# Branch attention of a two-block model: attended rows computed as features, from normalised exponentials that stream past stationary values

**Profiler page.** One profiled execution on the slowest core, in us unless ns is written; L12 is line 12 of the kernel. 1 busy time (PEld: TensorE's weight loads), 2 busy tenths in 40 slices (PEclk: granted clock), 3 DMA queues, 4 the chain that ended last, 5 costly groups with the idle time before them and its releaser, 6 DMA issues. The chain is left out here.

```text
span 1659.2 us, 26949 instructions
## 1 busy us (share of the span) xinstructions
PE 1618.7 (98%) x10929; PEld 1462.7 (88%) x10929; DVE 1096.2 (66%) x1546; ACT 891.0 (54%) x1401; POOL 421.0 (25%) x460
## 2 busy tenths in 40 slices
PE   8999999999999999999999999999999999999999
PEld 7867899987887889998889998999888999999997
DVE  6875665645576665655577768777646876867763
ACT  6465554434455555443456746566445684756652
POOL 2500100002341120000147802244204690214430
PEclk9999999999999999999999999999999999999999
DMA  7523376556340235665555434666546444366652
GB/s 278 174 77 102 103 206 193 185 197 213 99 135 27 77 102 171 187 185 195 174 195 165 147 134 151 185 185 190 182 153 221 159 153 130 132 203 187 191 178 76
DMA packets 287067, 265.30 MB, mean 160 GB/s; under 512 B 12256, under 2 KB 247520, under 8 KB 286944
## 3 DMA queue, kind: packets, MB, share of 16 engines
q1 hardware_dynamic: 286944, 263.59, 49.9%
HBM read 262.52 MB, written 1.05 MB: 159 GB/s over the span
## 5 line engine op out<-in xcount | busy, mean ns | idle before, releaser
L144 DVE TENSOR_TENSOR w_lo<-w_raw,w_hi 128x2048 fp32r<-128x2048 f32 (+2 forms) x244 | 565.6, 2321 | 288.6 <-ACT w_hi L143 283.5
L143 ACT ACTIVATE w_hi<-w_raw 128x2048 fp32r<-128x2048 f32 (+2 forms) x244 | 462.9, 1901 | 214.3 <-PE bank L529 125.4
L1881 PE MATMUL bank<-h_hi,w_hi 128*128 128x256 f32 x1984 | 565.3, 285 | 4.7 <-issue 1.2
L1882 PE MATMUL bank<-h_lo,w_hi 128*128 128x256 f32 x1984 | 561.2, 283 | 0.0
L1883 PE MATMUL bank<-h_hi,w_lo 128*128 128x256 f32 x1984 | 561.1, 283 | 0.0
L1881 PEld LDWEIGHTS bank<-h_hi,w_hi 128*128 128x128 f32 x1984 | 380.3, 192 | 8.2 <-issue 7.5
L1882 PEld LDWEIGHTS bank<-h_lo,w_hi 128*128 128x128 f32 x1984 | 380.5, 192 | 0.1
L1883 PEld LDWEIGHTS bank<-h_hi,w_lo 128*128 128x128 f32 x1984 | 380.4, 192 | 0.0
L456 PE MATMUL bank<-w_hi,h_hi 128*128 128x512 f32 (+1 forms) x288 | 113.5, 394 | 5.4 <-DVE w_lo L144 3.4
L2961 POOL TENSOR_TENSOR cffn_hidden<-cffn_conv 128x256 f32<-128x256 f32 x44 | 73.6, 1673 | 155.7 <-ACT cffn_conv L2992 155.7
L457 PE MATMUL bank<-w_lo,h_hi 128*128 128x512 f32 (+1 forms) x288 | 111.8, 388 | 0.0
(11 more groups left out here) (447 smaller groups left out, 2856.7 us busy)
## 6 DMA issues: line engine op xcount, KB each, us to landing
w_raw<-in_w_in SPq DMA_DIRECT2D x48, 1024.0 KB, 4.8
w_raw<-in_ffn_w_in SPq DMA_DIRECT2D x88, 512.0 KB, 4.7
w_raw<-in_w_up SPq DMA_DIRECT2D x88, 512.0 KB, 4.8
w_raw<-in_ffn_w_out SPq DMA_DIRECT2D x22, 1024.0 KB, 5.0
w_raw<-in_w_down SPq DMA_DIRECT2D x22, 1024.0 KB, 4.9
w_raw<-in_nsa_w_in SPq DMA_DIRECT2D x10, 1024.0 KB, 5.0
w_raw<-in_mem_w_kv SPq DMA_DIRECT2D x8, 1024.0 KB, 5.0
w_raw<-in_w_branch SPq DMA_DIRECT2D x8, 1024.0 KB, 4.9
```

What stands on the lines that cost most here:

```text
L143: return act.activation(hi, raw, ACT.Copy)
L144: return dve.tensor_tensor(self.lo[:, cut_slot, 0:k * n], raw, hi.bitcast(F32), ALU.subtract)
L1881: pe.matmul(out, h, hi[:, f, :], start=(f == 0), stop=False)
L1882: pe.matmul(out, h, lo[:, f, :], start=False, stop=False)
```

**Starting point.**

| | value |
|---|---|
| measured, median of 3 | 1660.45 us |
| the profiled execution | 1660.93 us, its span 1659.2 us |
| TensorE matmul busy | 1618.7 us, 98% of the span |
| VectorE busy | 1096.2 us, 66% |
| ScalarE busy | 891.0 us, 54% |
| GpSimd busy | 421.0 us, 25% |
| granted TensorE clock, mean | 0.998 |
| 893 to 960 us (pairs of the first layer): TensorE / VectorE / ScalarE / GpSimd busy | 67.0 / 50.2 / 48.3 / 48.9 us of 67 |
| VectorE multiply of 128x512 from PSUM (L3014), mean | 691 ns |

**Task.**

```python
def second_block(x, ...):
    for l in range(2):
        h = _rmsnorm(x, g_mix[l])
        proj = h @ w_in[l]
        gate_pre, a_in, na_qkv, dil_qkv, swa_q, swa_kv = jnp.split(proj, IN_SPLITS, axis=-1)
        y_a = _conformer_conv(a_in, ...)                    # 31 taps, layer norm, silu
        y_b = _neighbourhood_attn(q, k, v, na_rpb[l])       # softmax(q k / 8 + bias) v
        y_c = _dilated_attn(q, k, v)                        # softmax over three dilated key sets, merged
        y_d = _window_gqa_sink(q, k, v, swa_sink[l])        # p / (sum(p) + exp(sink - max)) v
        ys = jnp.stack([y_a, y_b, y_c, y_d], axis=2)
        branch = jnp.einsum('bsnc,ncd->bsnd', ys, w_branch[l])
        gates = jax.nn.sigmoid(gate_pre.reshape(bsz, seq, 4, 1024) + gate_b[l])
        x = x + jnp.sum(gates * branch, axis=2) @ w_out[l]
        x = x + _conv_ffn(_rmsnorm(x, g_ffn[l]), ...)
```

**Modification.** The 12 pairs are ordered by branch, heads and tile, so that both query tiles of a pair of heads follow each other. VectorE divides the exponentials by their sums before they are transposed (`dve_norm`, last in VectorE's step), and the transposes wait for that. The turned exponentials of two steps stand side by side in one buffer, and after every second step the values (128 keys x 64 features) are the stationary operand and 256 queries move; one head writes partitions 0 to 63 of the bank and the other 64 to 127. The result is already in features, so ScalarE and VectorE split it at once, and the pass of `Turn` over the output goes. The sink of the windowed branch is added by pairs of sums.

```diff
--- before.py
+++ after.py
@@ -825,19 +825,134 @@
                 after(dve, i)
 
 
-def plain_finish(att, units, width, out):
-
-    def finish(dve, g):
-        a, b = units * g, units * (g + 1)
-        inv = att.k.inverse[:, 0:units]
-        if g:
-            dve.wait_ge(att.stored, g)
-        dve.wait_ge(att.exps, b)
-        dve.reciprocal(inv, att.sums[:, a:b]).then_inc(att.fin, 1)
-        dve.wait_ge(att.fin, g + 1)
-        dve.tensor_tensor(out(g), att.k.bank[g % 2][:, 0:units * width].rearrange("p (h d) -> p h d", d=width),
-                          free(inv, [[1, units], [0, width]]), ALU.mult).then_inc(att.stored, 1)
-    return finish
+class FeatureAttention:
+    def __init__(self, k, name, pairs, hi, lo):
+        s = k.sems
+        self.k, self.pairs, self.hi, self.lo = k, pairs, hi, lo
+        self.scores, self.masked, self.exps = s(name + "_scores"), s(name + "_masked"), s(name + "_exps")
+        self.inverted, self.normed = s(name + "_inverted"), s(name + "_normed")
+        self.turned, self.copied, self.out = s(name + "_turned"), s(name + "_copied"), s(name + "_out")
+        self.y_hi, self.y_lo = s(name + "_y_hi"), s(name + "_y_lo")
+        self.stat = k.small(name + "_stat", [P, 2, 2 * len(pairs)])
+        self.neg_max, self.sums = self.stat[:, 0, :], self.stat[:, 1, :]
+
+    def score(self, i, u):
+        return self.k.bank[4 + u][:, i % 2 * S:i % 2 * S + S]
+
+    def value(self, m):
+        return self.k.bank[m % 2][:, 0:S]
+
+    def pe_values(self, pe, m):
+
+        pe.wait_ge(self.copied, 2 * m + 2)
+        if m >= 2:
+            pe.wait_ge(self.y_lo, m - 1)
+        for c in range(T):
+            for u, head in enumerate(self.pairs[2 * m]["heads"]):
+                rows = slice(64 * u, 64 * u + 64)
+                ins = pe.matmul(self.value(m)[rows, :], head["v"](c), self.k.turned[:, u, c * S:(c + 1) * S],
+                                start=(c == 0), stop=(c == T - 1))
+        ins.then_inc(self.out, 1)
+
+    def pe(self, pe, between):
+        n = len(self.pairs)
+        for i in range(n + 2):
+            if i < n:
+                if i:
+                    pe.wait_ge(self.masked, 2 * i)
+                for u, head in enumerate(self.pairs[i]["heads"]):
+                    ins = pe.matmul(self.score(i, u), head["q"], head["k"], start=True, stop=True)
+                ins.then_inc(self.scores, 1)
+            if 1 <= i <= n:
+                j = i - 1
+                pe.wait_ge(self.normed, j + 1)
+                if j >= 2:
+                    pe.wait_ge(self.copied, j - 1)
+                for u in range(2):
+                    for c in range(T):
+                        ins = pe.transpose(self.k.bank[6 + j % 2][:, u * S + c * P:u * S + (c + 1) * P],
+                                           self.k.exps[:, j % 2, u * S + c * P:u * S + (c + 1) * P],
+                                           self.k.ident[:, :])
+                ins.then_inc(self.turned, 1)
+            if i >= 3 and i % 2:
+                self.pe_values(pe, (i - 3) // 2)
+            between(pe, i)
+
+    def act_values(self, act, m):
+
+        act.wait_ge(self.out, m + 1)
+        act.activation(self.hi[:, m, :], self.value(m), ACT.Copy).then_inc(self.y_hi, 1)
+
+    def act(self, act, between):
+        for i in range(len(self.pairs)):
+            if i >= 2:
+                act.wait_ge(self.turned, i - 1)
+            for u in range(2):
+                unit = 2 * i + u
+                act.wait_ge(self.masked, unit + 1)
+                act.activation(self.k.exps[:, i % 2, u * S:u * S + S], self.k.masked[:, i % 2, u * S:u * S + S], ACT.Exp,
+                               bias=self.neg_max[:, unit:unit + 1], scale=-1.0,
+                               accum_out=self.sums[:, unit:unit + 1]).then_inc(self.exps, 1)
+            between(act, i)
+            if i >= 4 and i % 2 == 0:
+                self.act_values(act, (i - 4) // 2)
+
+    def dve_masks(self, dve, i):
+        p = self.pairs[i]
+        dve.wait_ge(self.scores, i + 1)
+        if i >= 2:
+            dve.wait_ge(self.exps, 2 * (i - 1))
+        for u, head in enumerate(p["heads"]):
+            unit = 2 * i + u
+            dve.tensor_tensor_reduce(
+                out=self.k.masked[:, i % 2, u * S:u * S + S], in0=self.score(i, u),
+                in1=head["mask"] if p["mask"] is None else p["mask"], scale=-p["scale"], scalar=head.get("start", 3e38),
+                op0=ALU.add, op1=ALU.min, accum_out=self.neg_max[:, unit:unit + 1]).then_inc(self.masked, 1)
+
+    def dve_norm(self, dve, i, add=None):
+
+        inverse = self.k.inverse[:, 2 * (i % 2):2 * (i % 2) + 2]
+        dve.wait_ge(self.exps, 2 * (i + 1))
+        if add is not None:
+            add(dve, i)
+        dve.reciprocal(inverse, self.sums[:, 2 * i:2 * i + 2]).then_inc(self.inverted, 1)
+        dve.wait_ge(self.inverted, i + 1)
+        exps = self.k.exps[:, i % 2, :].rearrange("p (u n) -> p u n", n=S)
+        dve.tensor_tensor(exps, exps, free(inverse, [[1, 2], [0, S]]), ALU.mult).then_inc(self.normed, 1)
+
+    def dve_copy(self, dve, j):
+
+        dve.wait_ge(self.turned, j + 1)
+        if j >= 2 and j % 2 == 0:
+            dve.wait_ge(self.out, j // 2)
+        dve.tensor_copy(free(self.k.turned[:, :, :], [[2 * S, 2], [S, T], [1, P]], j % 2 * P),
+                        free(self.k.bank[6 + j % 2][:, :], [[S, 2], [P, T], [1, P]])).then_inc(self.copied, 1)
+
+    def dve_values(self, dve, m):
+
+        dve.wait_ge(self.y_hi, m + 1)
+        dve.tensor_tensor(self.lo[:, m, :], self.value(m), self.hi[:, m, :].bitcast(F32), ALU.subtract)\
+           .then_inc(self.y_lo, 1)
+
+    def dve(self, dve, between, after, add):
+        n = len(self.pairs)
+        for i in range(n + 2):
+            if i < n:
+                self.dve_masks(dve, i)
+            between(dve, i)
+            if 1 <= i <= n:
+                self.dve_copy(dve, i - 1)
+            if i >= 5 and i % 2:
+                self.dve_values(dve, (i - 5) // 2)
+            after(dve, i)
+            if i < n:
+                self.dve_norm(dve, i, add)
 
 
 class MemoryRows:
@@ -2387,7 +2502,7 @@
         bias = k.small("bias", [P, 4, 6 * HD])
         near, dil, win = k.small("near", [P, HD]), k.small("dil", [P, T, S]), k.small("win", [P, T, S])
         diff = k.small("diff", [P, 2, S], I32)
-        neg_sink, sink_exp = k.small("neg_sink", [P, 4]), k.small("sink_exp", [P, 2, 4])
+        neg_sink, sink_exp = k.small("neg_sink", [P, 4]), k.small("sink_exp", [P, 4, 2])
         padded = k.small("padded", [P, 2, S + TAPS - 1])
         sig = k.small("sig", [P, 2, S])
         conv = k.small("conv", [P, 2, S])
@@ -2423,14 +2538,12 @@
         turn_segment = [0, 0, None, None, 2, 2, 4, 4, 4, 4, 3, 3]
         pairs = []
         for branch in range(3):
-            for t in range(T):
-                for h in range(2):
-                    group = 2 * branch + t
+            for h in range(2):
+                for t in range(T):
                     mask = (None, dil[:, t, :], win[:, t, :])[branch]
                     v = (NA_Q + 2 * S, DL_Q + 2 * S, SW_V)[branch]
                     pairs.append({
-                        "keys": S, "scale": 0.125, "mask": mask, "cols": [2 * HD * h, 2 * HD * h + HD],
-                        "units": [4 * group + 2 * h, 4 * group + 2 * h + 1], "last": h == 1,
+                        "scale": 0.125, "mask": mask,
                         "heads": [{
                             "q": feat[HD * (i % 2):HD * (i % 2) + HD, (6, 4, 0)[branch] + i // 2, t * P:(t + 1) * P],
                             "k": feat[HD * (i % 2):HD * (i % 2) + HD, (8, 10, 2)[branch] + i // 2, :],
@@ -2438,25 +2551,20 @@
                         } | ({"mask": bias[:, i, 2 * HD * (1 - t):2 * HD * (1 - t) + S]} if branch == 0 else {})
                           | ({"start": neg_sink[:, i:i + 1]} if branch == 2 else {}) for i in (2 * h, 2 * h + 1)],
                     })
-        att = Attention(k, "att", pairs, lambda i, u: (4 + u, i % 2 * S))
+        att = FeatureAttention(k, "att", pairs, y_hi[:, 2:8, :], y_lo[:, 2:8, :])
         sink_in, sink_out, sink_added = s("sink_in"), s("sink_out"), s("sink_added")
-
-        store = plain_finish(att, 4, HD, lambda grp: proj[:, grp % 2, (NA_Q, DL_Q, SW_Q)[grp // 2]:][:, 0:S]
-                             .rearrange("p (h d) -> p h d", d=HD))
-
-        def finish(dve, grp):
-            if grp >= 4:
-                i = grp - 4
-                a0, a1 = 4 * grp, 4 * grp + 4
-                dve.wait_ge(att.exps, a1)
-                dve.wait_ge(sink_out, i + 1)
-                dve.tensor_tensor(att.sums[:, a0:a1], att.sums[:, a0:a1], sink_exp[:, i, :], ALU.add)\
-                    .then_inc(sink_added, 1)
-                dve.wait_ge(sink_added, i + 1)
-            store(dve, grp)
-
-        turn_out = Turn(k, "out", [at(c + P * i) for c in (NA_Q, DL_Q, SW_Q) for i in range(2)],
```

(52 more changed lines are left out.)

**Estimate beforehand.** TensorE was taken to bound these stages; 9 to 12 us of new waits per layer against 1 to 5 us of saved work gave likeliest plus 7 per layer, 14 in two layers: 1674 us, range 1663 to 1686.

**Outcome.** The edit cost 1.0% of the run time.

The changed kernel takes 1677.59 us (median of 5 runs, 1677.48 to 1677.71), against 1660.45 us before: the ratio is 1.0103, with a 95% interval of 1.0092 to 1.0114. It is 17.1 us slower.

The account below looks back on a forecast made before the run.

Parts of the forecast that it names:

- TensorE's own work falls by 1 to 5 us per layer: Per layer, 12 value products (9.7 us) and twelve output transposes (about 1.5 us) go; six wide products cost 6 to 10 us.
- The first transposes start near 903 us: In the first step the division follows mask work ending at 901.55 us; transposes, before at 896.62, wait 6 us or more.
- About 3 us more of waits in the next three steps, later ones even: VectorE's chain of 8 to 9.5 us against TensorE steps of about 6.9 or 8.2 us; later steps about even.
- Nine to 12 us of waits per layer: Idle TensorE per layer from the first step's wait and the next three steps; nothing gives it back.
- The division's duration: In the first step VectorE's division was to take 0.85 to 1.95 us after the mask preparation.
- The size: Net loss of 4 to 11 us per layer, likeliest 7, so 14 us in two layers; chance of slower 0.87.

**Why the prediction was right.**

The forecast was 1674 us with a range of 1663 to 1686, and slower; measured were 1677.59 us, 17.1 us above the 1660.45 us before.

**Main cause.** The change made TensorE's transposes wait for a division that stands last in VectorE's step, behind the cut of the next weights, which itself waits for ScalarE to round them. In the two layers together TensorE waits 20.2 us for it. With the division moved ahead of the cut and nothing else changed, the kernel took 1655.23 us: 22.4 us less than the changed kernel and 5.2 us less than before. So the place of the division in VectorE's queue cost more than the whole loss of 17.1 us, and hid a gain.

**TensorE's own work falls by 1 to 5 us per layer: right.** The prediction set 9.7 us of old value products (64 columns move) and 1.5 us of output transposes against six new ones (256 columns move) of 1.0 to 1.7 us. With the division left out, the kernel took 1653.27 us, 3.6 us per layer below the kernel before, and TensorE was busy for 4.6 us less per layer. A new product is eight passes in 1.08 us, and a step with one took 8.18 us there, against 6.96 without: 1.2 us.

**The first transposes start near 903 us: right.** They start at 903.28, after a wait of 6.51 us. The trace of the kernel before had the end of VectorE's mask work at 901.55 us, which is where the division was to be queued, and the rest was one addition.

**About 3 us more of waits in the next three steps, later ones even: too little.** In the first layer the second transposes do not wait, the third wait 1.98 us, the fourth do not, and two later ones wait 0.57 us each. Nine to 12 us of waits per layer were forecast, and 10.1 stand in the trace, but slow passes hide a part. With the waits filled by passes of no use the clock stayed at 1.00, and there the hold-up (how much later the transposes start than right behind the scores) was 4.7 us in these three steps and 1.2 us in the later ones, 12.6 us per layer in all.

**What the prediction had left out is the clock.** Behind the wait of 6.51 us the granted clock is 0.50 for some 5.4 us, so that gate passes come 0.21 us apart instead of 0.12, and the eight passes behind the wait of 1.98 us take 1.91 us instead of 1.08. This is why the second transposes do not wait: TensorE spent about 2 us in slow passes instead. It hardly adds to the total. With thrown-away passes in the waits the kernel took 1676.88 us, with an interval that overlaps that of the changed kernel, since the next division ends when VectorE is through with its chain.

**The division's duration.** The prediction allowed 0.85 to 1.95 us for the division, and the first one took 1.75. Nearly all of that is the multiply over 128x512. It took 0.69 us where GpSimd was idle and about 1.5 where GpSimd was adding the convolution's taps (median of 24: 1.51). The Trainium skill, "SBUF — State Buffer", section "SBUF: two separate sides", says that a VectorE instruction with two SBUF inputs and a GpSimd instruction that reads SBUF exclude each other; the two levels agree, but no run here took the taps away to show it. By these rows it is a small part of the loss in the first step: with a multiply of 0.69 us in place of 1.56 the first wait would still be about 5.6 us (an estimate).

**The size.** The net was forecast at 14 us, and 17.1 were measured. TensorE's gain was forecast at 6 to 7 us and came to 7.1. The waits were forecast at 21 us (the middle) and came to 20.2; these two alone give 13.1. The rest is the slow passes: TensorE was busy for 1614.5 us in the changed kernel and for 1609.6 us in the one without the division, which runs the same passes. The 20.2 us of waits and these 4.9 us make 25.1, and with the waits filled and the clock at 1.00 the hold-up was 12.6 us per layer, about the same. So the term that was too small is the hold-up by VectorE's chain, about 25 us and not 21; less the gain of 7.1 us this gives 18, 1 us more than measured.

**What else could have been the cause.** That 1.5 us of division in each of 24 steps overload VectorE: with the division ahead of the cut VectorE was busy for 52.9 of 57 us, TensorE still for 55.5, and the time fell to 1655.23 us. That the mask work ahead of the division is to blame: with the division between the cut and the mask work the first wait fell from 6.5 to 3.7 us, but the time stayed at 1676.2 us, as the same work then delayed the next step. Only with the division ahead of the cut too, and so ahead of the wait for ScalarE's rounding, did the time come down. That the slower clock is to blame: with the clock kept at 1.00 the kernel still took 1676.88 us.

**What to carry to other kernels.**

When a result gets a new reader, look at where its producer stands in the queue of its engine, and not only at what it costs: here the same multiply was worth 22 us by its place. Find the end of what stands ahead of it in the trace of the kernel before, and compare it with the start of the reader; one subtraction gives the stall of the first step. For the later steps compare the whole round of the chain (masks, exponentials, rounding, cut, division) with the round of the engine that is to stay full. An instruction that others wait for goes ahead of work that is only needed a step later, and best into a gap in which its engine waits anyhow.

**What the runs showed of the hardware.**

- TensorE's granted clock was 0.50 (1.2 GHz) behind an idle 6.51 us and back at 1.00 about 5.4 us after TensorE resumed; in the second layer, behind 6.52 us, it was back after 2.7 us. Filled with passes of no use, the same stretch kept 1.00.
- The length of a wait alone did not tell whether slow passes follow. Behind a wait of 1.98 us in the first layer eight passes took 1.91 us instead of 1.08; behind one of 1.73 us in the second layer, and behind one of 1.98 us in the run with the division between the cut and the mask work, they took 1.08. In that run the transposes right behind a wait of 3.71 us ran at full rate (0.66 us), and the gate passes were slow from 1.1 to 4.5 us after TensorE resumed.
- A slower clock behind a wait can cost next to nothing: the stretch from 904 to 908.6 us held 23 matmuls at 0.50 and 41 at 1.00, and the next transposes started at 912.67 and 912.70 us, in the second case behind 1.94 us of filling passes.
- The same multiply on VectorE over 128x512 took 0.69 us while GpSimd was idle and about 1.5 us beside GpSimd's additions. With the division ahead of the cut it took 1.0 to 1.3 us beside them, but the cut behind it then took about 3.0 us in several steps, where it takes 2.29 otherwise.
